# Fetching the keys beside the last value rounds and spreading the own tokens' work over the end of the states loop

**Trace summary.** How to read it: one execution, slowest core, us unless ns; L and a number is a source line. 1 busy time by engine, 2 the same in 40 slices (tenths; PEclk the granted TensorE clock), 3 DMA queues, 4 the chain that set the end, 5 groups by cost and what they waited for, 6 DMA issues and landing times. The chain is left out here.

```text
span 2067.6 us, 30195 instructions; the slowest of 8 cores (2053.5 to 2067.6 us)
## 1 busy us (share of the span) xinstructions
PE 1732.8 (84%) x12797; PEld 1440.6 (70%) x12797; DVE 1028.5 (50%) x1502; ACT 651.6 (32%) x1050; POOL 426.9 (21%) x292
## 2 busy tenths in 40 slices
PE   2988899999999999986998574788888753697798
PEld 2776687888888887765787453566666642697797
DVE  6455335342534444368997023655555419733354
ACT  4224212221212212234565013344444433112233
POOL 2152322332223222200001232111111116300000
PEclk9898999999999999998999875777777765568799
DMA  6042201221022101234141261111111110113694
GB/s 183 21 134 61 61 15 47 61 62 41 21 62 61 56 10 57 83 71 121 33 102 53 68 232 36 19 20 24 24 24 24 42 41 20 35 18 117 206 304 152
DMA packets 193064, 146.05 MB, mean 71 GB/s; under 512 B 91823, under 2 KB 173871, under 8 KB 192930
## 3 DMA queue, kind: packets, MB, share of 16 engines
q1 hardware_dynamic: 187634, 126.42, 21.7%
q0 software_dynamic: 5296, 17.71, 2.6%
HBM read 124.10 MB, written 19.99 MB: 70 GB/s over the span
## 5 line engine op out<-in xcount | busy, mean ns | idle before, releaser
L109 PE MATMUL f_up<-l_x_hi,f_w_hi 128*128 128x512 f32 x704 | 281.5, 400 | 3.9 <-DVE f_t L902 3.9
L110 PE MATMUL f_up<-l_x_lo,f_w_hi 128*128 128x512 f32 x704 | 280.5, 398 | 0.0
L111 PE MATMUL f_up<-l_x_hi,f_w_lo 128*128 128x512 f32 x704 | 280.3, 398 | 0.0
L893 DVE TENSOR_TENSOR f_up<-f_up,l_rstd 128x1024 f32<-128x1024 f32 x44 | 54.1, 1230 | 283.7 <-PE f_up L111 283.7
L109 PEld LDWEIGHTS f_up<-l_x_hi,f_w_hi 128*128 128x128 f32 x704 | 133.6, 190 | 36.8 <-issue 4.5
L110 PEld LDWEIGHTS f_up<-l_x_lo,f_w_hi 128*128 128x128 f32 x704 | 133.7, 190 | 32.4 <-issue 0.2
L111 PEld LDWEIGHTS f_up<-l_x_hi,f_w_lo 128*128 128x128 f32 x704 | 133.6, 190 | 32.5
L109 PE MATMUL f_dn<-f_a_hi,f_wo_hi 128*128 128x512 f32 x352 | 140.0, 398 | 15.3 <-DVE l_h L916 8.5
L725 ACT ACTIVATE f_t<-f_up,l_taps 128x1024 f32<-128x1024 f32 x44 | 53.1, 1207 | 315.9 <-DVE f_up L893 315.9
L795 POOL TENSOR_TENSOR f_w_lo<-l_ff_w,f_w_hi 128x1024 fp32r<-128x1024 f32 x42 | 109.2, 2621 | 167.4 <-ACT f_w_hi L717 167.3
L110 PE MATMUL f_dn<-f_a_lo,f_wo_hi 128*128 128x512 f32 x352 | 139.0, 395 | 0.0
(11 more groups left out here) (555 smaller groups left out, 3632.6 us busy)
## 6 DMA issues: line engine op xcount, KB each, us to landing
l_ff_w<-ffn_in SPq DMA_DIRECT2D x44, 512.0 KB, 6.1
l_ff_w<-ffn_in SPq DMA_DIRECT2D x22, 1024.0 KB, 13.6
f_wo<-ffn_out SPq DMA_DIRECT2D x11, 1024.0 KB, 5.8
l_ff_wo<-ffn_out SPq DMA_DIRECT2D x11, 1024.0 KB, 14.5
l_mix_w<-w_rkv SPq DMA_DIRECT2D x10, 512.0 KB, 3.9
fn_x<-fnet_fold SPq DMA_DIRECT2D x8, 512.0 KB, 4.9
fn_xr<-x_feat SPq DMA_DIRECT2D x8, 512.0 KB, 3.9
scr_h<-l_h SPq DMA_DIRECT2D x8, 512.0 KB, 3.8
```

Of the source, the lines that this page charges most:

```text
L109: pe.matmul(out, whi, xhi, start=first, stop=False)
L110: pe.matmul(out, whi, xlo, start=False, stop=False)
L111: return pe.matmul(out, wlo, xhi, start=False, stop=last)
L893: dve.tensor_tensor(flat, flat, rstd[:, :], ALU.mult).then_inc(s_scl, 1)
```

**Timings so far.**

| stretch of the trace (us from the start) | what happens | granted clock of TensorE |
|---|---|---|
| 1130 to 1172 | last two value rounds; VectorE has done its last work there | 1.0 until 1150 |
| 1179 to 1201 | gathers; TensorE has no work | 0.50 (1180 to 1200) |
| 1201 to 1208 | 8 transposes and 16 instructions of small matmuls for the own values | 0.59 (1200 to 1220) |
| 1208 to 1219 | hidden layer of the gate, 32 matmul instructions, with gaps | 0.59 |
| 1219 to 1234 | receptance, 8 groups | 1.00 (1220 to 1240) |
| 1234 to 1241 | gate, second factor | 1.00 |
| 1242 to 1693 | states loop, TensorE busy 41 to 43 of every 50 us in its middle | 0.73 to 0.76 |
| 1674 to 1693 | links of the last tile, nothing between them | 0.67 (1650 to 1700) |

**Task.**

```
r, k, v = mix(0) @ w_rkv[0], mix(1) @ w_rkv[1], mix(2) @ w_rkv[2]   # mix(i): token blended with its two neighbours
g       = sigmoid(mix(5) @ g1) @ g2
kk      = k * k_k / norm;  k_dir, b_dir, decay from k and two low-rank paths
state   = state * decay + (state @ -kk) b_dir^T + v k_dir^T         # over all tokens, both directions
y       = state @ r;  out = (groupnorm(y) + bonus) * g @ w_o
```

**Change tried.**

`windows` is gone. The gather indices are loaded early, and GpSimd issues the 14 key gathers in `mix_project` after the scatters of the ninth round, into the memory where the hidden state `h` lay. The rest of `windows` moves into `states`: the gathers of hidden tokens to the body of i = 6, the weights' loads behind the sending of the last tile's blocks, the mixing on VectorE into i = 6, the transposes and the gate's first factor into i = 7, one receptance group after each of the links 0 to 7 of the last body (i = 8), and the gate's second factor between its later links. Scratch tiles of `states` share memory with the staging buffers of this work, and the raw bias and rows have memory of their own, so that the squares of tile 0 no longer stand behind them.

```
@@ mix_project, GpSimd
+                def fetch_keys():
+                    pool.wait_ge(s_fetch, 16)
+                    pool.wait_ge(s_hid, 32)
+                    for i in range(RS):
+                        pool.wait_ge(s_st[i], 16 * (KEYS // RS))
+                    pool.wait_ge(s_y, 2 * len(steps))
+                    pool.wait_ge(s_pick, BLOCKS + 1)
+                    for n in range(NPOS):
+                        at = bass.IndirectOffsetOnAxis(fetch[:, G_POS + n:G_POS + n + 1], 0)
+                        pool.indirect_dma_start(kall[:, n, :, :].rearrange("p k t -> p (k t)"), None, scr["key"],
+                                                at).then_inc(s_key, 16)
...
                     if job == "v":
                         scatter(r)
+                        if r == len(rounds) - 4:
+                            fetch_keys()
                 old_sems.clear(pool)
+                pool.wait_ge(s_key, 16 * NPOS)
@@ states, SyncE (after send_blocks(i + 1), when i + 1 == KT - 1)
+                def load_own():
+                    sp.wait_ge(s["dve"], V_N * KT)
+                    sp.dma_start(g1, ...); sp.dma_start(g2a, ...); sp.dma_start(g2b, ...)
+                    for q in range(QUARTERS):
+                        sp.dma_start(w0[:, q * KQ:(q + 1) * KQ, :], ...)
@@ states, GpSimd, in body(i)
+                    if i + 1 == KT - 1:
+                        pool.wait_ge(s["dve"], V_N * KT)
+                        for m in range(EDGE):
+                            gather(hg[:, m, :], "h", G_OWN + m, s_h)
...
+                    if i + 1 == KT - 1:
+                        for m in range(EDGE):
+                            gather(kg[:, m, :], "key", G_OWN + m, s_own_key)
+                        gather(vg, "vrow", G_VALUE, s_value)
+                        gather(ve, "vrow", G_VALUE + 1, s_value)
...
                 send_snaps(KT - 1)
+                old_sems.clear(pool)
@@ states, ScalarE, in body(i)
                         for n in places if linked else ():
                             carry(i - 1, n)
+                            if i == KT and n == 2:
+                                own_keys()
+                            if i == KT and n == 8:
+                                act.wait_ge(s["r"], 1)
+                                for dst, src in taken_out(r_o, r_bank):
+                                    act.copy(dst, src).then_inc(s["r_out"], 1)
+                            if i == KT and n == 12:
+                                act.wait_ge(s["gate"], 1)
+                                for dst, src in taken_out(g_o, g_bank):
+                                    act.copy(dst, src).then_inc(s["own"], 1)
...
                     if early:
+                        squares(t)
                         if t == 0:
                             act.wait_ge(s["rows"], 128)
                             act.copy(bias[:, :], raw_bias[:, :]).then_inc(s["set_a"], 1)
                             act.copy(rows[:, :], raw_rows[:, :]).then_inc(s["set_a"], 1)
-                            act.wait_ge(s["set_v"], 2)
-                        squares(t)
                     steps(2, 3, 4, 5)
+                    if i == KT - 1:
+                        own_values()
@@ states, VectorE
+                def mix_own(n):
+                    dst, m = x[n], mu[:, n, :, :]
+                    for k in range(KT):
+                        dve.tensor_scalar(dst[:, k, :], hn_o[:, k, 1:WIN + 1], own[:, n, k:k + 1], None,
+                                          ALU.mult).then_inc(s_x[n], 1)
+                    for z in range(2):
+                        dve.wait_ge(s_x[n], KT * (z + 1))
+                        for k in range(KT):
+                            dve.scalar_tensor_tensor(dst[:, k, :], hn_o[:, k, 2 * z:2 * z + WIN], m[:, k, z:z + 1], dst[:, k, :],
+                                                     ALU.mult, ALU.add).then_inc(s_x[n], 1)
+                def own_inputs():
...
+                    dve.wait_ge(s_h, 16 * EDGE)
+                    for c, src in edges(hg, 2, 0, KT):
+                        dve.tensor_copy(wide_h[:, :, c], src).then_inc(s["wide"], 1)
...
+                    mix_own(1)
...
                         some(mid, take, "L", i + 1, g)
+                    some(i == KT - 2, own_inputs)
                     some(early, prepare, t, V_NORM)
                     some(early, prepare, t, V_SCAN)
                     some(mid, substitute, i + 1, range(1, 8))
...
                     some(late, operator, i, 3)
+                    some(i == KT - 2, mix_own, 0)
@@ states, TensorE
+                def own_hidden():
+                    pe.wait_ge(s_value, 32)
+                    pe.wait_ge(s["act"], A_N * KT)
+                    for t in range(KT):
+                        f = slice(t * P, (t + 1) * P)
+                        pe.transpose(pa[:, t // 4, (t % 4) * P:(t % 4 + 1) * P], vg[:, f], idn[:, :])
+                        mm = pe.matmul(pw[:, 2 * t:2 * t + 2], ve[:, f], idn[0:2, 0:2], start=True, stop=True)
...
+                    for n, (f, m) in enumerate(((0, P), (P, RG - P))):
+                        for k in range(KT):
+                            mm = pe.matmul(g_bank[0][0:m, n * WIN:(n + 1) * WIN], g1[:, k, f:f + m], x[1][:, k, :], start=k == 0,
+                                           stop=k == KT - 1)
+                def receptance(t):
...
+                    for k in range(KT):
+                        mm = pe.matmul(tile(r_bank, t), w0[:, k, t * P:(t + 1) * P], x[0][:, k, :], start=k == 0, stop=k == KT - 1)
+                def gate(tiles):
...
+                    for t in tiles:
+                        f = slice(t * P, (t + 1) * P)
+                        pe.matmul(tile(g_bank, t), g2a[:, f], hida[:, :], start=True, stop=False)
+                        mm = pe.matmul(tile(g_bank, t), g2b[:, f], hidb[:, :], start=False, stop=True)
...
                     def one_link():
                         if linked:
-                            link(i - 1, next(left))
+                            n = next(left)
+                            link(i - 1, n)
+                            if i == KT and n < KT:
+                                receptance(n)
...
                     one_link()
+                    if ends:
+                        own_hidden()
...
                     one_link()
+                    if i == KT:
+                        gate(range(0, 2 * PER))
...
+                    if i == KT:
+                        gate(range(2 * PER, KT))
                     one_link()
```

More of the change, by code:

```diff
@@ L970, in _, with mix_project @@
                 split_next(3)
-def mix_project(nc, sems, old_sems, put_sems, io, scr, h, rstd, w_hi, w_lo, w, gain, mu, pick, spare):
+def mix_project(nc, sems, old_sems, put_sems, io, scr, fetch, kall, h, rstd, w_hi, w_lo, w, gain, mu, pick, spare):
     RX, RY, RS, RW = 14, 4, 4, 3
@@ L1019, in mix_project @@
         s_st = [b.sem(f"s_st{i}") for i in range(RS)]
+        s_fetch = b.sem("s_fetch")
+        s_key = put_sems.make("mp_s_key")
         s_put = [put_sems.make(f"mp_s_put{i}") for i in range(RS)]
@@ L1094, in _ @@
                 sp.dma_start(place[:, :], io["place"]).then_inc(s_place, 16)
+                sp.dma_start(fetch[:, :], io["gather"]).then_inc(s_fetch, 16)
                 sp.dma_start(lw[:, :, :], io["w1"].rearrange("(k p) n -> p k n", p=P)).then_inc(s_lw, 16)
@@ L1107, in _ @@
                     store(r)
-                sp.wait_ge(s_pick, BLOCKS + 1)
-                sp.dma_start(scr["own_rstd"], own_rstd[:, :]).then_inc(s_hid, 16)
+                    if r == len(rounds) - 3:
+                        sp.wait_ge(s_hid, 32)
+                        sp.wait_ge(s_pick, BLOCKS + 1)
+                        sp.dma_start(scr["own_rstd"], own_rstd[:, :]).then_inc(s_hid, 16)
                 for i in range(RS):
@@ L1181, in scatter @@
                         pool.indirect_dma_start(scr["vt"], at, out[:, m % RS, :], None).then_inc(s_put[m % RS], 16)
+                def fetch_keys():
[9 more added lines that the diff above has]
+                                                at).then_inc(s_key, 16)
                 pool.wait_ge(s_place, 16)
-                for r, (job, _hf, _part) in enumerate(rounds):
+                for r, (job, _hf, part) in enumerate(rounds):
                     if job == "v":
                         scatter(r)
+                        if r == len(rounds) - 4:
+                            fetch_keys()
                 old_sems.clear(pool)
+                pool.wait_ge(s_key, 16 * NPOS)
             @block.vector
@@ L1483, in states @@
-def states(nc, sems, io, scr, kall):
+def states(nc, sems, old_sems, put_sems, io, scr, fetch, keys, first, k_o, hn_o, wide_h, v_o, hid_o, r_o, g_o):
     NB, LEN = CH // 16, NPOS * CH
@@ L1494, in states, with edges @@
     UNITS = (slice(0, 8), slice(8, NPOS))
+    QUARTERS, EDGE = 4, 4
+    KQ = KT // QUARTERS
+    PER = HALF // WIN
     def size(c):
         return c.stop - c.start
```

(119 more changed lines are left out.)

190 lines of the change are left out of this document (22 added, 168 removed).

**After the run.** New time over old: 0.9853, so faster.

The changed kernel takes 2040.86 us (median of 4 runs, 2038.05 to 2044.03) against 2071.99 us before, measured beside it: a ratio of 0.9853 with a 95% interval of 0.9839 to 0.9868, faster by 31.1 us. In some executions of a kernel the cores of one die show a lower granted clock and the time is longer (2159.03 us with 0.78 to 0.80 on four cores, for a kernel that otherwise took 2058.50 to 2062.08), so all times and ratios here are of the other executions. The profiled execution spans 2039.4 us on its slowest core, core 2; the median of its eight cores is 2029.0 us, against 2063.9 us before.

What follows compares the result with a forecast made beforehand. The program was taken to stand still 62.5 us for the own tokens between projections and states loop; 41 come back in the loop, 21.5 stay gained, plus about 1 from squares, giving 2049 us, range 2037 to 2062.

Steps and rivals of the forecast that it cites:

- The gathers fit under the value rounds and cost nothing: Last value rounds: 14 key gathers take about 17.4 us of GpSimd's 22.97 us idle time, land by 1179, charged nothing.
- The removed stage is 62.5 us: Between projections and states loop: the own-token stage, from 1179.38 to 1241.91 us, is removed whole, 62.5 us.
- 1 was charged: Start of the states loop: squares no longer waiting for the bias rows give about 1 us more gain.
- VectorE's mixing costs 5 us in the tile before the last: Tile before the last: about 10 us of small VectorE operations, against 6.90 us of earlier idle time, charged 5.
- Transposes, hidden products and sigmoids cost 13 us between two links: Last tile's body: transposes (7.3 us) and hidden products (about 4) between two links, sigmoids behind them, charged 13.
- The last links cost 12 for receptance, 6 for the gate and 3 for copies: Last links: eight receptance groups at 2.4 us less 0.9 hidden, 12; gate 6; ScalarE's copies of keys, receptance and gate 3.
- the charges of 41 us: Inside the states loop and at its end: all returning own work together, 41 of the 62.5 us removed.
- the 2 charged: End of the states loop: the semaphore clearing adds 2 us.

**Why the prediction was right.**

The prediction was 2049 us, with 2037 to 2062 as the range; the kernel took 2040.86 us against 2071.99. Faster was right, and so was the account in kind: a stage of its own disappears, and a large part of its length is paid again inside the loop behind it, 41 of 62.5 us by the prediction and 36.0 of 63.9 us by the traces.

**The main cause.** The stretch between the projections and the states loop, in which each core worked for its own tokens alone, is gone: 63.9 us in the median of the cores. Of this, 34.8 us come back in the last three bodies of the loop: 9.7, 10.7 and 14.4 us. The remaining 29.1 us are nearly all of the measured 31.1. Each half of the change by itself gives little. With the keys fetched beside the value rounds and the own work left in its stage the kernel took 2063.88 us against 2070.83: 7.0 us, since the stage stayed at 56.8 us through its chain of gathers, transposes, receptance and gate. With the own work moved and the keys fetched between the stages it took 2060.82 us: 10.0 us, since the gathers then stood alone for 21.4 us. The two sum to 17.0 us, and together they give 31.1: in the old stage the keys' transfers and the own work covered each other, and either one keeps most of the stage standing when the other leaves.

**"The gathers fit under the value rounds and cost nothing": right on six cores, wrong on two.** GpSimd issued them in 17.3 us, from 1131.04 to 1148.31 on core 2. From the scatter of the ninth round to that of the last it took 49.6 us on all eight cores before, and 49.6 to 49.9 on six cores after. On cores 1 and 3 it took 54.1 and 54.7, with 2.0 and 2.6 us in which TensorE stood idle without a releaser that the profile shows, and on core 1 a granted clock of 0.83 in place of 1.00 over 10 us of it. With the gathers behind the rounds all eight cores had 49.6 again, and with the keys' fetch as the only change cores 1 and 3 had 54.6, so the fetch is what lengthens them; by what means is open. It is still worth it: putting the gathers behind the rounds cost 20.0 us.

**"The removed stage is 62.5 us": right for the core that was read, 1.4 us short for the median.** The stage took 61.0 to 66.0 us on the eight cores. The start of the loop brought 1.6 us (1 was charged), the five full bodies another 1.7, which was not foreseen.

**"VectorE's mixing costs 5 us in the tile before the last": about right for the mixing, but the body grew by 9.7.** The prediction set 10 us of small operations against an idle stretch of 6.90 us. That stretch was a wait for a transfer, and the mixing could not use all of it: on core 6 the gathered hidden tokens came 3.23 us into it, the operations took 11.3 us, and the substitution behind them began 14.9 us after VectorE's last operation ahead of the stretch, where it had been 7.3. TensorE then waited 5.94 us for VectorE's additions (0.23 before). On cores 4 to 7 this wait grew by 3.5 to 5.8 us, and the body by 6.7 to 9.5. Without 16 of the mixing operations the wait fell to 1.28 us on core 6, and the body from 45.0 to 41.7 us in the median of cores 4 to 7. The step that failed is to take the mixing for all that the body pays. The weights' load also falls into it, but with 4 MB of it moved away the body took 43.8 us on those cores, hardly less than the 44.1 to 45.0 of the kernels in which it stayed, so the load's share there is small at most. The rest of the growth, above all on cores 0 to 3, is open.

**"Transposes, hidden products and sigmoids cost 13 us between two links": right in mechanism, 10.7 measured.** On core 2 the block from the first transpose to the next link lasts 1615.88 - 1601.20 = 14.7 us, all of it in the way of the chain. The operators behind it then ran faster than before: the first merge of this body took 1.85 us in place of 3.25. The Trainium skill, in "PSUM — Partial Sum Buffer", section "Engine vs sequencer instructions", says that matmuls start and complete in program order; the trace agrees, as the link behind the block starts only at 1615.88, 15.1 us after the one ahead of it.

**"The last links cost 12 for receptance, 6 for the gate and 3 for copies": too high, 14.4 in place of 21.** The mis-sized term is the receptance. It was priced at the clock of 0.7 that this stretch had before, when nothing stood between the links, with 2.4 us for a group (1.88 / 0.7 would even be 2.7, and the charge 14). With the groups in place TensorE has no idle time there, the granted clock is 1.00, and a group took 1.99 us. The table by stretch (length, busy us by engine, granted clock, DMA share, GB/s) for the last links of the kernel before and for the links with receptance after, both on core 2:

```profile
1674.50:1692.00 17.50, 5.81 (x52) 3.52 (x52) 0.00 (x0) 9.93 (x32) 0.00 (x0) 0.58 0.01 1
```

```profile
1636.00:1654.00 18.00, 18.00 (x164) 16.50 (x160) 0.00 (x0) 8.15 (x28) 0.00 (x0) 1.00 0.01 1
```

A clock granted at 1.00 throughout is the level of 2.4 GHz; at 0.58 most of the stretch is at 1.2 GHz. A link with its group took 2.25 us; before, a link alone took 17.5 / 13 = 1.35 us. Eight times the difference is 7 us for all of the receptance, which alone took 15.05 us. The links behind it, with the gate and the copies among them, took 13.9 us in place of 6.8, so these two cost 7.1 where 9 was charged. With receptance and gate behind the links instead, the links fell to a granted clock of 0.53 and the kernel took 2047.91 us, 7.1 us more.

**Not in the account at all:** the part of the kernel behind the states, which the change hardly touches, took 362.3 us in place of 366.2 in the median. Before, seven cores had 366.0 to 366.3 us there and one 361.5; after, the cores lie between 352.8 and 365.7. The kernels with one half of the change had a median of 361.0 there as well, and the one with receptance and gate behind the links 352.8. A stretch of it with 1,088 to 1,091 matmul records took 68.4 us at a granted clock of 0.83 on core 2 before, 68.1 at 0.83 on core 2 after, and 60.2 at 0.96 on core 5 after. Why the clock falls out differently there was not tried, so these 4 us are not credited to the change.

In sum the charges of 41 us met 36.0 (with 1.2 at the loop's end for the 2 charged), and the removed stage was 1.4 larger; these 6.4 us are most of the 8 between forecast and measurement. That the sum came so near is in part luck: the body before the last was 4.7 us dearer than charged, and the other places 9.7 cheaper. The rest lies in the small differences elsewhere, which the medians don't resolve: all stretches together sum to 33.6 us, while the slowest core sets the measured 31.1.

**What to carry to other kernels.**

Look for a stage in which the strongest engine is idle or works on small things, and ask for each of its parts where an idle stretch of the same engine lies; then count what comes back at the new place, body by body, since the engines take their instructions in order: here 36.0 of 63.9 us came back. Look at every core, since a transfer beside busy work can be free on most and cost on some, as the 4.5 and 5.1 us on two of eight cores here. When two parts of a stage cover each other, as transfers and a chain of work do, moving one of them shows little, and the gain comes only when both are gone. Small matmuls put into a chain that waits for another engine can be cheaper than their price in the idle clock: read the granted clock that the filled stretch will have, not the one it has.

**What the hardware showed that was not expected.**

Filling the waits of the last body raised TensorE's granted clock from 0.58 to 1.00, so that 15.05 us of receptance cost about 7 us there. In the Trainium skill, "TensorE: Matmul & The Clock Gate", section "Loop structure matters more than you think", matmuls that stay back to back are said to keep the clock, and a long wait for a DMA between them to lose it. The waits here are shorter ones for ScalarE's scaling, 0.7 to 1.1 us behind each link, and the trace shows the same direction: 1.00 where groups stand between the links and 0.53 to 0.58 where links stand alone.

The same body of the same kernel differs by 7 us between cores (44.3 to 51.3 us for i = 6) once it holds weight loads, gathers and block transfers, with a DMA share near 1 in its second half, while before it took 36.3 to 38.7 us on all of them. A part of it is time for which TensorE's records show no releaser, 0.5 to 5.2 us in this body by core and at most 0.3 before. With the 4 MB of receptance weights moved away it was 0.3 us on cores 4 to 7, but still 2.2 to 6.9 on cores 0 to 3. The same kind of idle time stands in the value rounds of cores 1 and 3 while the gathers' transfers run; what it is was not found.
